# First FFN of a hybrid decoder layer: its last 14 chunks' gate and up as seven products, and weight sums issued from the opening on

## The chip, the cores and the metric

The kernel runs on one core of a Trainium2 chip (trn2). Its time is device microseconds (us), as a median over runs: 1370.82 us before the change, three runs from 1370.68 to 1373.19. The engines are named as in the profile: PE is the tensor engine (PEld its weight loads), DVE the vector engine, ACT the scalar engine, POOL the GpSimd engine, SP the sync engine, which here issues most of the DMAs. A "q" behind a name (SPq, POOLq) is that engine's queue of DMAs.

## The reference

One step of a macaron layer on 512 prompt tokens and 8 decode tokens, together 520 tokens, at width D = 1024, all in float32:

```python
def half_ffn(x, g, w_gate, w_up, w_down):        # D_FF = 2816
    h = rmsnorm(x, g)
    return x + 0.5 * ((silu(h @ w_gate) * (h @ w_up)) @ w_down)

x = half_ffn(x, ...)                 # first FFN
x = x + mixer(rmsnorm(x), ...)       # gated short convolution and sparse attention, merged by gates
x = half_ffn(x, ...)                 # second FFN
y = rmsnorm(x)
```

The mixer also reads paged caches for the 8 decode sequences (rows gathered by a page table), writes new cache rows, and returns the window state shifted by one row (`win_kv_sample`, 8 x 511 rows: one copy of 4088 KB).

## The kernel before

**Tokens and products.** The activations stand transposed in SBUF: 8 blocks of 128 features by 520 tokens. The tokens are two halves of 260 (HT), called low and high. A float32 product is made of three matmuls: weights and activations are each split into a high half in fp32r (`whi`, `xh`) and the rest (`wlo`, `xl`), and `whi*xh + whi*xl + wlo*xh` is summed in PSUM. A *unit* is 128 output rows over all 520 tokens: 8 blocks of input x 3 x 2 token halves = 48 matmuls of 128x128 by 260 (`unit`, L2134). Half units in the mixer's branch stage take only 4 blocks of input.

**Weights of a classic unit.** SP loads two units' weights at a time (1 MB) into one of two buffers `raw`. ACT copies the high half to one of four slots of `whi` (`hi`, L904) once the unit that used the slot four units before is done. POOL subtracts and writes the low half (`lo`, L744). PE waits for `lo_done`. PSUM has eight banks, four pairs; a unit takes the next pair once it has been emptied (`acc_free`).

**First FFN.** D_FF is 22 chunks of 128. Gate and up units alternate in pairs: 12 chunks (24 units), then 8 down units over these 12 chunks, then 10 chunks and 8 down units: 60 units, all classic. DVE multiplies each bank by the tokens' scale, ACT takes the silu, DVE multiplies gate and up and splits the product (`hh` by ACT, `hl` by DVE, L1411); for each down unit DVE adds half the bank to the residual `xT` (L1418) and, in the second pass, ACT and DVE prepare and split the new x for the mixer.

**Second FFN.** It already takes gate and up of two chunks over all tokens in seven products instead of eight: a scheme of Strassen's kind over (low, high tokens) and (first, second half of the input). Per group of two chunks the products are g1, S2, g2, S3, S1, u2, S4, each 2 x 4 x 3 = 24 matmuls of 260 columns (`product`, L2481). Four of the seven weights are sums and differences of quarters of `w_gate` and `w_up` (S1 to S4); they don't depend on the activations and are made in DRAM (`weight_sum1` to `weight_sum4`). Three of the operands are sums over the tokens' halves. The chunks go in three passes of 8, 8 and 6, each followed by 4 pairs of down units (`down_pair`, L2504). Weights go through a ring of six slots (L701, 512 KB a load): ACT makes the high half (`hi6`, L1211), DVE the low half (`lo6`, L1836), four loads ahead. POOL does nothing there.

**How the weight sums are made.** For each slice of two chunks POOL issues eight DMAs of 512 KB from DRAM to DRAM: four plain copies (`copied`, L802) and four that accumulate (`added`, L808), in steps of eight (`sums_step`, L811), where a round's additions work on what earlier rounds copied or added. At the start of each round POOL waits until all that it issued has landed. The 11 slices, 88 DMAs, are issued beside the units of the first FFN and the mixer's first stage, one behind each even unit's `lo` and two behind each odd one's, except beside the first FFN's last nine units.

**The opening.** Before the first FFN the kernel compresses the gathered cache rows of the 8 decode sequences, one batch each 15.78 us. POOL gathers batch b by an indirect DMA (L735) as soon as the batch before the previous one has been turned by PE; the gathered batch is needed by PE one period later. Beside that POOL makes row sums of x (L774 to L782).

**Between the first FFN and the mixer.** SP issues in order: the first FFN's loads, the copy of the window state (L601), a small copy of the convolution state, then the mixer's loads (L616, L618), two of which may be in flight before a `raw` buffer has to come free. The mixer has 23 units of input projection (M1), the attention, 32 units of branch projections (M3, four full units and four half units in turn) and 8 of output projection (M4).

Of the kernel before, what the change touches and what calls it, by code (L numbers as in the profile page):

```python
# [62 lines left out]
KB = DFC - KA  # L63


FFN_UNITS = 2 * DFC + 2 * DC
# [4 lines left out]
U_END = U_F2 + FFN_UNITS  # L71
# [6 lines left out]
G_ST = [DC, DC + 1 + FFN_UNITS, U_F2 + DC + 2]  # L78
OFF_F1, OFF_M, OFF_F2 = DC + 1, DC + 2, DC + 3
F2_G0 = U_F2 + OFF_M  # L80


def phase_of(u):

    for base in (U_F1, U_F2):
        if base <= u < base + FFN_UNITS:
            v = u - base
            return DC if v < 24 else KA if v < 32 else DC if v < 52 else KB
    if U_M3 <= u < U_M4:
        return DC if (u - U_M3) % 8 < 4 else 4  # L90
    return DC


def group(u):
    return u + (OFF_F1 if u < U_M1 else OFF_M if u < U_F2 else OFF_F2)
# [27 lines left out]
F2_CHUNKS = (8, 8, 6)  # L123
F2_GROUPS = (4, 4, 3)
PRODUCTS = ("g1", "S2", "g2", "S3", "S1", "u2", "S4")
FIRST_PRODUCTS = ("g1", "S1", "g2", "S2", "S3", "u2", "S4")
EMPTIED = ("S2", "g2", "S3", "S1", "u2", "S4")
FIRST_EMPTIED = ("S2", "S3", "S1", "g2", "u2", "S4")
RING6 = 6
SLICES = DFC // 2  # L130
AHEAD = 4


def products(ph, gr):
    return FIRST_PRODUCTS if (ph, gr) == (0, 0) else PRODUCTS


def f2_base(ph):
    return sum(7 * F2_GROUPS[q] + 2 * DC // 2 for q in range(ph))


def f2_load(ph, gr, name):
    return f2_base(ph) + 7 * gr + products(ph, gr).index(name)


def f2_down(ph, dp, q):
    return f2_base(ph) + 7 * F2_GROUPS[ph] + 2 * dp + q


F2_LOADS = f2_base(3)  # L150


def f2_group(ph, gr):
    return sum(F2_GROUPS[:ph]) + gr


def f2_emptied(ph, gr, name):

    order = FIRST_EMPTIED if (ph, gr) == (0, 0) else EMPTIED
    return 6 * f2_group(ph, gr) + order.index(name) + 1  # L160


def down_k(ph, q):
    return min(4, F2_CHUNKS[ph] - 4 * q)


def ring_k(n):

    for ph in range(3):
        r = n - f2_base(ph) - 7 * F2_GROUPS[ph]  # L170
        if 0 <= r < DC:
            return down_k(ph, r % 2)
    return 4


def down_emptied(ph, d):
    return 2 * (DC * ph + d) + 1
# [6 lines left out]
def build(nc, a):  # L184

    with ExitStack() as ctx:
# [79 lines left out]
        hh = at("hh", A0, [P, KA, T], F32R)  # L266
        hl = at("hl", A0 + HB, [P, KA, T], F32R)
# [103 lines left out]
        gd = at("gd", C0 + 1024 + 2 * CHB, [P, T])  # L371
# [3 lines left out]
        gs = at("gs", C0 + 1024 + 2 * CHB, [P, 2, T])  # L375
        nu = at("nu", C0 + 1024 + 4 * CHB, [P, 2, T])
# [7 lines left out]
        def split6(t, n, k=4):  # L384

            s = n % RING6
            if s < 2:
                return t[:, 2 * s:2 * s + 2, 8:8 + k, :]
            return t[:, (U_M4 + s + 2) % WS, 0:8, :].rearrange("p (e k) n -> p e k n", e=2)[:, :, 0:k, :]

        def weight6(t, n, e, k):

            s = n % RING6
            return t[:, 2 * s + e, 8 + k, :] if s < 2 else t[:, (U_M4 + s + 2) % WS, 4 * e + k, :]

        gate2, up2, down2 = a["ffn2_w_gate"][0], a["ffn2_w_up"][0], a["ffn2_w_down"][0]
        sums = [nc.dram_tensor(f"weight_sum{k + 1}", (DC // 2 * P, DFF), F32, kind="Internal").ap() for k in range(4)]
# [3 lines left out]
        def pair_of(g):  # L401

            t = g - group(U_M1)
            return (6, 0, 2)[(t - 16) % 3] if 16 <= t < 23 else 2 * (g % WS)
# [12 lines left out]
        def halves(xt, n):  # L417
# [56 lines left out]
        hi6_done, lo6_done, down_half, s1_done, g2n_ready, down_ev, x2_done = map(  # L474
            sem, ("ring_hi", "ring_lo", "down_half_done", "s1_done", "gate_n2_ready", "down_emptied", "ffn2_x_done"))

        def lo6_wait(eng, n):

            eng.wait_ge(lo6_done, n + 1)
# [71 lines left out]
        def _(sp):  # L551
# [12 lines left out]
            for t, n in ((cmask, "c_cmask"), (tri, "c_tri"), (valid, "c_valid"), (mcs, "c_mcs"), (e16, "c_e16"),  # L564
                         (e8, "c_e8"), (cs, "c_cs")):
                sp.dma_start(t[:], a[n]).then_inc(const_loaded, 16)
# [8 lines left out]
            def ffn_loads(n0, gate, up, down):  # L575
                for first, k, iters in ((0, KA, KA // 2), (KA, KB, KB // 2)):
                    for m in range(2):
                        slot_free(n0 + m)
                        sp.dma_start(raw[(n0 + m) % 2][:, 0:DC, :], (gate, up)[m][:, :, first * P:(first + 2) * P])\
                            .then_inc(raw_loaded[(n0 + m) % 2], 16)  # L580
                    with sp.Fori(1, iters) as i:
                        for m in range(2):
                            src = (gate, up)[m][:, :, first * P:][:, :, bass.ds(i * (2 * P), 2 * P)]
                            slot_free(n0 + m, i, 4)
                            sp.dma_start(raw[(n0 + m) % 2][:, 0:DC, :], src).then_inc(raw_loaded[(n0 + m) % 2], 16)
                    n0 += 2 * iters
                    rows_ = down[first * P:(first + k) * P, :].rearrange("(k p) n -> p k n", p=P)
                    for m in range(4):
                        slot_free(n0 + m)
                        sp.dma_start(raw[(n0 + m) % 2][:, 0:k, :], rows_[:, :, 2 * P * m:2 * P * (m + 1)])\  # L590
                            .then_inc(raw_loaded[(n0 + m) % 2], 16)
                    n0 += 4
# [6 lines left out]
            ffn_loads(L_F1, kview(a["ffn1_w_gate"][0]), kview(a["ffn1_w_up"][0]), a["ffn1_w_down"][0])  # L599
# [86 lines left out]
            for m in range(4):  # L686
# [3 lines left out]
            half_rows = {"g1": gate2[0:DCV], "g2": gate2[DCV:D], "u2": up2[DCV:D],  # L690
                         "S1": sums[0], "S2": sums[1], "S3": sums[2], "S4": sums[3]}

            def load6(n, src, k=4):

                if n < 2:
                    sp.wait_ge(lo_done, U_M4)
                elif n < RING6:
                    sp.wait_ge(lo_done, U_M4 + (6 if n < 4 else 8))
                else:
                    lo6_wait(sp, n - RING6)  # L700
                sp.dma_start(raw6(n, k), src).then_inc(ring_loaded[n % RING6], 16)  # L701

            sp.wait_ge(sums_added, 16 * 4 * SLICES)
            first_chunk = 0
            for ph in range(3):
                for gr in range(F2_GROUPS[ph]):
                    c0 = (first_chunk + 2 * gr) * P
                    for name in products(ph, gr):
                        load6(f2_load(ph, gr, name), kview(half_rows[name])[:, :, c0:c0 + 2 * P])
                for dp in range(DC // 2):  # L710
                    for q in range(2):
                        r0, k = (first_chunk + 4 * q) * P, down_k(ph, q)
                        load6(f2_down(ph, dp, q), kview(down2[r0:r0 + k * P])[:, :, 2 * P * dp:2 * P * (dp + 1)], k)
# [1895 lines left out]
```

## Time and profile before

| | |
|---|---|
| median of three runs | 1370.82 us (1370.68 to 1373.19) |
| the profiled execution | 1373.05 us, of it the span 1371.2 us |
| PE, PEld | 1336.0 us (97%), 1280.0 us (93%) |
| DVE | 725.3 us (53%) |
| ACT | 568.7 us (41%) |
| POOL | 457.7 us (33%) |
| DMA | 215.45 MB, mean 157 GB/s |

The table gives each engine's busy time and its share of the span in one profiled execution. Issuing DMAs and waiting aren't counted as busy. A row of a timeline is one instruction, or several of the same kind: start, length, engine, line, operation, what it writes and reads, and in brackets how long the engine had been idle before it and who ended that. The chain of waits is followed back from the last instruction to what released each step, so a long piece of one engine in it means that nothing else held the kernel up there. In the windows view each engine has its busy time with the number of instructions in brackets, in the order PE, PEld, DVE, ACT, POOL; then come PE's granted clock as a share of full speed, the mean busy share of the DMA engines, and GB/s.

### The profile page before, as it was taken

Reading aid. Unit: us, or ns where it says so; the run is one execution under the profiler, and the core shown is the slowest. Engines: PE = TensorE matmul, PEld = TensorE weight load, DVE = VectorE, ACT = ScalarE, POOL = GpSimd, SP = SyncE. Lnnn points to the kernel's source line nnn. Section 1 sums busy time; section 2 is a strip of 40 time slices with the busy share of each in tenths; the row PEclk is TensorE's granted clock in tenths of the full one; section 3 lists DMA queues with packets and bytes.
Section 4 is the critical chain, followed back from the end, with each engine's and each line's share of the span. In section 5 each row is a group of like instructions: output and inputs, shape, how many; then the busy total and the mean of one; then the engine's idle time right before and its main releaser. Section 6 shows DMA issues by size and latency. Waiting matters only on the chain.

```text
span 1371.2 us, 26793 instructions
## 1 busy us (share of the span) xinstructions
PE 1336.0 (97%) x11340; PEld 1280.0 (93%) x11340; DVE 725.3 (53%) x1121; ACT 568.7 (41%) x891; POOL 457.7 (33%) x305
## 2 busy tenths in 40 slices
PE   5999999999999999999999999999999999999998
PEld 5999899999999999999865569999999999999997
DVE  4777333340023266746667752222797746764763
ACT  5767622231122321222467754333555413442444
POOL 4430365575466544653035435444300000000000
PEclk9999999999999999999999999999999999999999
DMA  8631177897788754984444343323445534652521
GB/s 298 226 123 62 55 234 210 228 254 166 168 227 224 191 200 153 216 186 117 140 156 176 133 139 93 93 92 108 154 124 167 172 119 130 198 159 88 177 70 63
DMA packets 164183, 215.45 MB, mean 157 GB/s; under 512 B 7206, under 2 KB 153354, under 8 KB 161860
## 3 DMA queue, kind: packets, MB, share of 16 engines
q1 hardware_dynamic: 131852, 134.48, 31.3%
q0 software_dynamic: 32016, 79.70, 21.9%
q8 instruction: 62, 1.02, 0.3%
q14 instruction: 21, 0.17, 0.0%
q10 hardware_dynamic: 232, 0.09, 0.0%
HBM read 210.49 MB, written 54.09 MB: 193 GB/s over the span
## 4 chain that ended last, share of the span: by engine, by line
PE 90%; DVE 3%; ACT 3%; DMA 1%; POOL 1%; issue 1%; SPq 0%; ACTq 0%; DVEq 0%
PE bank L2134 50%; PE bank L2481 15%; PE bank L2504 9%; PE bank L2071 6%; PE bank L1996 4%; DMA w<-w_cmpv 1%; PE bank L2260 1%; POOL sm L848 1%; PE bank L2287 1%; ACT sm L1092 1%; PE bank L2333 1%; ACT XT1h L947 0%; PE bank L2318 0%; ACT XT0h L947 0%; DVE kt L1642 0%
## 5 line engine op out<-in xcount | busy, mean ns | idle before, releaser
L744 POOL TENSOR_TENSOR wlo<-raw,whi 128x1024 fp32r<-128x1024 f32 (+3 forms) x121 | 295.2, 2441 | 346.7 <-ACT whi L904 342.1
L904 ACT ACTIVATE whi<-raw 128x1024 fp32r<-128x1024 f32 (+3 forms) x122 | 127.3, 1046 | 409.9 <-PE bank L2134 403.8
L2134 PE MATMUL bank<-xh,whi 128*128 128x260 f32 x1312 | 265.7, 284 | 0.4 <-DVE vcS L1321 0.4
L2134 PE MATMUL bank<-xh,wlo 128*128 128x260 f32 x1312 | 264.8, 284 | 0.0
L2134 PE MATMUL bank<-xl,whi 128*128 128x260 f32 x1312 | 264.4, 283 | 0.0
L2134 PEld LDWEIGHTS bank<-xh,whi 128*128 128x128 f32 x1312 | 203.1, 189 | 1.1 <-DVE vcS L1321 0.5
L2134 PEld LDWEIGHTS bank<-xh,wlo 128*128 128x128 f32 x1312 | 202.7, 189 | 0.0
L2134 PEld LDWEIGHTS bank<-xl,whi 128*128 128x128 f32 x1312 | 202.2, 189 | 0.0
L1211 ACT ACTIVATE whi<-raw 128x1024 fp32r<-128x1024 f32 (+1 forms) x101 | 101.3, 1033 | 75.9 <-PE bank L2504 56.9
L1836 DVE TENSOR_TENSOR wlo<-raw,whi 128x1024 fp32r<-128x1024 f32 (+1 forms) x101 | 120.1, 1198 | 22.3 <-ACT whi L1211 22.3
L1404 DVE TENSOR_TENSOR tmp<-bank,rr 128x520 f32<-128x520 f32 x44 | 30.8, 700 | 148.5 <-PE bank L2134 148.4
L2481 PE MATMUL bank<-th,whi 128*128 128x260 f32 x264 | 74.6, 282 | 0.0
L2481 PE MATMUL bank<-tl,whi 128*128 128x260 f32 x264 | 74.4, 282 | 0.0
L2481 PE MATMUL bank<-th,wlo 128*128 128x260 f32 x264 | 74.4, 282 | 0.0
L2504 PE MATMUL bank<-h2h,whi 128*128 128x260 f32 x352 | 71.0, 283 | 0.0
L2134 PE MATMUL bank<-hl,whi 128*128 128x260 f32 x352 | 70.9, 283 | 0.0
L2504 PE MATMUL bank<-h2h,wlo 128*128 128x260 f32 x352 | 70.9, 283 | 0.0
L2134 PE MATMUL bank<-hh,wlo 128*128 128x260 f32 x352 | 70.8, 282 | 0.0
L2504 PE MATMUL bank<-h2l,whi 128*128 128x260 f32 x352 | 70.8, 282 | 0.0
L2134 PE MATMUL bank<-hh,whi 128*128 128x260 f32 x352 | 70.7, 282 | 0.0
L1314 DVE TENSOR_TENSOR XT0l<-bank,XT0h 64x512 fp32r<-64x512 f32 x64 | 44.1, 689 | 26.2 <-ACT XT0h L947 25.4
L848 POOL TENSOR_SCALAR sm<-sm,fct 128x512 f32<-128x512 f32 (+3 forms) x32 | 38.7, 1219 | 48.7 <-DVE fct L1677 48.4
(424 smaller groups left out, 3081.9 us busy)
## 6 DMA issues: line engine op xcount, KB each, us to landing
raw<-weight_sum SPq DMA_DIRECT2D x44, 512.0 KB, 3.9
raw<-w_mix_in SPq DMA_DIRECT2D x17, 1024.0 KB, 5.4
weight_sum<-ffn_w_up POOLq DMA_DIRECT2D x33, 512.0 KB, 8.0
weight_sum<-ffn_w_gate POOLq DMA_DIRECT2D x33, 512.0 KB, 5.2
raw<-ffn_w_gate SPq DMA_DIRECT2D x11, 1024.0 KB, 6.5
raw<-ffn_w_up SPq DMA_DIRECT2D x11, 1024.0 KB, 7.5
weight_sum<-weight_sum POOLq DMA_DIRECT2D x22, 512.0 KB, 7.8
raw<-ffn_w_gate SPq DMA_DIRECT2D x22, 512.0 KB, 4.1
```

Of the source, the lines that this page charges most:

```text
L744: pool.tensor_tensor(tile(wlo, w, k, u), raw_tile(u), tile(whi, w, k, u).bitcast(F32), ALU.subtract)\
L848: pool.tensor_scalar(v, v, fct[:, 0, i:i + 1], None, ALU.mult).then_inc(big_p, 1)
L904: act.activation(dst, src, ACT.Copy).then_inc(hi_done, 1)
L1211: act.activation(split6(whi, n, k), raw6(n, k).rearrange("p k (e n) -> p e k n", e=2), ACT.Copy).then_inc(hi6_done, 1)
L1314: ins = tt(dst, src, hi_.bitcast(F32), ALU.subtract)
L1404: tt(two(dst[:, :]), acc(g), two(rr[:, :]), ALU.mult).then_inc(acc_free, 1)
L1836: tt(split6(wlo, n, k), raw6(n, k).rearrange("p k (e n) -> p e k n", e=2), split6(whi, n, k).bitcast(F32), ALU.subtract)\
L1996: return pe.transpose(dst, src, ident[0:n, 0:n])
L2071: ins = pe.matmul(hid, w[:, kk, j, :], x[kk][b % 2][:, s, r:r + NCMP, :].rearrange("p c g -> p (c g)"), start=(s + r + n == 0), stop=(s == ...
L2134: ins = pe.matmul(acc(g)[:, h, :], w[:, u % WS, c, :], x[:, h * HT:(h + 1) * HT], start=(c == 0 and n == 0), stop=(c == k - 1 and n == 2))
L2481: ins = pe.matmul(bank[:, k0 + e, 0:HT], weight6(w, n, e, k), x[:, k, :], start=(open_ and k == 0 and m == 0), stop=(k == 3 and m == 2), s ...
L2504: ins = pe.matmul(bank[:, k0 + 2 * e + h, 0:HT], weight6(w, n, e, k), x[:, c, h * HT:(h + 1) * HT], start=(c == 0 and m == 0), stop=(q == ...
```

## The change

The first FFN takes its first 8 chunks as before (16 gate and up units, then 8 down units over these 8 chunks, `first_part`), and the other 14 chunks as the second FFN does: 7 groups of seven products, in passes of 8 and 6 chunks with 4 down pairs behind each. The functions of the second FFN now take a stage number `st` (0 or 1) and serve both; stage 0 has N1 = 65 loads through the ring. The seven products' sums over the tokens are made by DVE (`token_sums`) and split by ACT (`turned_sums`) beside the 8 classic down units. In the last pass the new x is prepared and split for the mixer block by block, behind each down block.

```diff
+PHASES = ((8, 6), (8, 8, 6))
+ST_FIRST = (F1_FIRST, 0)
+SLICES = tuple((DFC - c) // 2 for c in ST_FIRST)
...
 # PE
+            first_part(last_compressed)
+            pe.wait_ge(x2_done, 6)
+            for ph in range(2):
+                for gr in range(groups(0, ph)):
+                    for name in products(0, ph, gr):
+                        product(0, ph, gr, name)
+                for dp in range(DC // 2):
+                    down_pair(0, ph, dp)
...
 # DVE
+            first_part()
+            token_sums(0)
+            token_sums(1)
+            ms.did(ts(nrr[:, :], rr[:, :], -0.5, None, ALU.mult))
+            for d in range(DC):
+                g = group(U_M1 - DC + d)
+                dve.wait_ge(grp_done, g + 1)
+                stt(two(xT[:, d, :]), acc(g), 0.5, two(xT[:, d, :]), ALU.mult, ALU.add).then_inc(acc_free, 1)
+                if d in (2, 3, 5, 6):
+                    lo6(0, d - (2 if d < 4 else 3))
...
+                down_part(0, ph, prep if ph == 1 else None)
...
+            def token_sums(k):
+                for c in range(4):
+                    t = tmp[7][:, 0:HT]
+                    ms.wait()
+                    if k == 0:
+                        ms.did(ts(t, xT[:, c, high], gain(c), None, ALU.mult))
+                        ms.wait()
+                        ms.did(stt(u1f[:, c, :], xT[:, c, low], gain(c), t, ALU.mult, ALU.subtract))
+                        ms.wait()
+                        ins = stt(u2f[:, c, :], xT[:, c + 4, high], gain(c + 4), u1f[:, c, :], ALU.mult, ALU.add)
+                    else:
+                        ms.did(ts(t, xT[:, c + 4, high], gain(c + 4), None, ALU.mult))
+                        ms.did(stt(u4f[:, c, :], xT[:, c + 4, low], gain(c + 4), u2h[:, c, :].bitcast(F32), ALU.mult, ALU.subtract))
+                        ms.wait()
+                        ms.did(stt(xlf[:, c, high], xT[:, c, high], gain(c), t, ALU.mult, ALU.subtract))
+                        ins = tt(u4f[:, c, :], u4f[:, c, :], u2l[:, c, :].bitcast(F32), ALU.subtract)
...
+                dve.wait_ge(x2_done, 3 * k + 2)
+                if k == 0:
+                    ms.did(tt(u1l[:, :, :], u1f[:, :, :], u1h[:, :, :].bitcast(F32), ALU.subtract))
+                    tt(u2l[:, :, :], u2f[:, :, :], u2h[:, :, :].bitcast(F32), ALU.subtract).then_inc(x2_done, 1)
+                    dve.wait_ge(x2_done, 3)
...
 # ACT, beside the 8 classic down units
+            for d in range(DC):
+                if d < 4:
+                    hi(U_M1 - 4 + d)
+                if d == 1:
+                    turned_sums(0)
+                if d == 2:
+                    turned_sums(1)
+                if d in (1, 2):
+                    hi6(0, d - 1)
...
 # SP
+            first_loads(kview(gate_[0]), kview(up_[0]), down_[0])
...
+                            if name[0] == "S" and first_chunk + gr == 0:
+                                sp.wait_ge(sums_added, 16 * 4 * (SLICES[0] + SLICES[1] * st))
...
+            stage_loads(0)
+            lo6_wait(sp, 0, N1 - 1)
+            sp.wait_ge(h_ready, H0[1])
+            sp.dma_start(cs[:], a["c_cs"]).then_inc(const_loaded, 16)
 
             sp.dma_start(a["win_kv_sample"][0, :, 0:SEQ - 1], a["state_win_kv"][0, :, 1:SEQ]).then_inc(win_s, 16)
```

The weight sums are now 7 slices for the first FFN and 11 for the second, 56 and 88 DMAs. The order within a round and the wait at its start stay. `sums_steps(st, n)` issues the next n of a stage's DMAs; SP waits for the first FFN's sums ahead of its first load of an S weight. POOL places them so:

```diff
             for b in range(2, DB):
                 pool.wait_ge(xt_tp, 8 * (b - 1))
                 gather(XC[b % 2], 0, b, xc_loaded[b % 2])
...
                 if b < 7:
                     row_sums(b - 2)
+                sums_steps(0, 4)
...
-            for u in range(U_F1, U_M3 - 1):
+            for k in range(12, 16):
+                pool.wait_ge(hid_done, k)
+                sums_steps(0, 3)
+            for u in range(U_F1, U_M1):
                 lo(u)
-                for _ in range(0 if U_M1 - 9 <= u < U_M1 else 2 if u % 2 else 1):
-                    sums_step(step)
-                    step += 1
...
+                sums_steps(0, 1 if u < 16 else 2)
+            for ph in range(len(PHASES[0])):
+                for dp in range(DC // 2):
+                    for q in range(2):
+                        lo6_wait(pool, 0, down_at(0, ph, dp, q))
+                        if ph == 0 or dp < 2:
+                            sums_steps(1, 2)
+            for u in range(U_M1, U_M3 - 1):
+                lo(u)
+                sums_steps(1, 1)
...
-            for j in range(1, 8):
-                lo(U_M3 + j)
-            with pool.Fori(1, 4) as i:
-                for j in range(8):
-                    lo(U_M3 + j, i, 8)
+            for u in range(U_M3 + 1, U_M4):
+                lo(u)
+                if u >= U_M3 + 4:
+                    sums_steps(1, 2)
```

Besides, the table of cosines is loaded behind the first FFN, the statistics' matmul waits for all earlier banks (`acc_free >= g`, before `g - WS + 1`), a few scratch tiles are placed anew, and what the loops of the second FFN counted is now counted by functions of the stage.

## Rows read from the trace of the kernel before

**Rows 1.** DMA view, whole run: queues; issues (xcount, KB each, us to landing).
```profile
q0 software_dynamic: 32016, 79.70, 21.9%
...
weight_sum<-ffn_w_up POOLq DMA_DIRECT2D x33, 512.0 KB, 8.0
weight_sum<-ffn_w_gate POOLq DMA_DIRECT2D x33, 512.0 KB, 5.2
...
raw<-ffn_w_up SPq DMA_DIRECT2D x11, 1024.0 KB, 7.5
...
XC<-cache_cmp_kv,idx POOLq DMA_INDIRECT x8, 8.7
```

**Rows 2.** Chain of waits, whole run: start us, us, what; three rows.
```profile
163.29 377.68 PE bank L2134 x3144
...
1135.78 80.43 PE bank L2481 x672
...
1322.69 34.63 PE bank L2504 x288
```

**Rows 3.** Groups by form, DVE, 955 to 1040 us: busy us, mean ns.
```profile
L1836 DVE TENSOR_TENSOR wlo<-raw,whi 128x1024 fp32r<-128x1024 f32 x15 | 18.2, 1216 | 2.4 <-ACT whi L1211 2.4
...
L1868 DVE TENSOR_TENSOR tf<-b2f,tf 128x260 f32<-128x260 f32 x4 | 1.7, 429 | 0.1
```

**Rows 4.** Timeline 294.9 to 299.2 us: start us, us, engine, line.
```profile
294.97 3.50 POOL L744 TENSOR_TENSOR wlo<-raw,whi 128x1536 fp32r<-128x1536 f32 x1 [1.12 <-ACT whi L904]
...
295.70 3.32 DVE L1411 TENSOR_TENSOR hl<-tmp,hh 128x520 f32 x1 [0.83 <-ACT hh L1008]
```

**Rows 5.** Timeline of ACT, 958 to 1036 us.
```profile
969.96 1.04 ACT L1211 ACTIVATE whi<-raw 128x1024 fp32r<-128x1024 f32 x1
```

**Rows 6.** Timeline of SP's queue, 140 to 700 us.
```profile
488.21 0.85 SPq L601 DMA_DIRECT2D win_kv_sample<-state_win_kv  x1
...
502.19 15.36 SPq L616 DMA_DIRECT2D raw<-w_mix_in  x4
```

**Rows 7.** DMA view, issues of 502 to 503 us.
```profile
raw<-w_mix_in SPq DMA_DIRECT2D x2, 512.0 KB, 13.1
```

**Rows 8.** Groups by line, whole run: busy us, mean ns.
```profile
L744 POOL TENSOR_TENSOR wlo<-raw,whi 128x1024 fp32r<-128x1024 f32 (+3 forms) x121 | 295.2, 2441 | 346.7 <-ACT whi L904 342.1 <-DMA weight_sum<-ffn_w_gate 4.2
...
L808 POOL DMA_DIRECT2D weight_sum<-ffn_w_up x22 | 24.7, 1211 | 0.0
...
L808 POOL DMA_DIRECT2D weight_sum<-weight_sum x22 | 23.6, 1126 | 15.0 <-DMA weight_sum<-ffn_w_gate 15.0
...
L802 POOL DMA_DIRECT2D weight_sum<-ffn_w_gate x33 | 20.8, 633 | 1.2 <-issue 1.2
...
L1978 DVE TENSOR_TENSOR gd<-bank,nrr 128x520 f32<-128x520 f32 x24 | 16.8, 699 | 55.8 <-PE bank L2504 55.7
```

**Rows 9.** Timeline of POOL, 59 to 76 us.
```profile
75.00 0.97 POOL L735 DMA_INDIRECT XC<-cache_cmp_kv,idx  x1 [9.30 <-PE bank L1996]
```

**Rows 10.** Windows view, opening and branch stage (last: PE clock, DMA share, GB/s).
```profile
59.22:75.00 15.78, 15.78 (x138) 15.47 (x137) 11.62 (x19) 11.11 (x19) 6.07 (x9) 1.00 0.36 133
823.14:957.17 134.03, 134.03 (x1106) 134.03 (x1107) 36.86 (x46) 49.96 (x63) 62.78 (x33) 0.99 0.30 92
```

**Rows 11.** DMA view, 580 to 610 us in 40 slices: GB/s.
```profile
GB/s 209 100 171 322 384 375 257 199 201 193 197 201 198 195 197 199 176 128 261 365 389 251 15 0 0 0 0 0 0 0 0 0 0 0 66 248 370 382 357 245
```

**Rows 12.** Timeline of POOL, 815 to 960 us.
```profile
880.53 2.38 POOL L744 TENSOR_TENSOR wlo<-raw,whi 128x1024 fp32r<-128x1024 f32 x1 [2.03 <-ACT whi L904]
```

**Rows 13.** Timeline of PE, 1033 to 1035 us.
```profile
1033.27 0.36 PE L2481 MATMUL bank<-b2h,whi 128*128 128x260 f32 x1 [2.96 <-ACT s L1263]
...
1034.52 0.42 PE L2481 MATMUL bank<-b2h,whi 128*128 128x260 f32 x1
1034.74 0.42 PE L2481 MATMUL bank<-b2l,whi 128*128 128x260 f32 x1
```

**Rows 14.** Windows view, start of the second FFN; columns as above.
```profile
1033.20:1038.00 4.80, 4.73 (x27) 4.76 (x28) 4.35 (x6) 2.77 (x3) 0.00 (x0) 0.64 0.54 145
```

More of the change, by code:

```diff
@@ L70 @@
 U_F2 = U_M4 + 8
-U_END = U_F2 + FFN_UNITS
 L_F1, L_M1 = 0, FFN_UNITS // 2
@@ L138, in f2_base @@
[L138 to L164, printed above, removed]
@@ L689, in _ @@
                     .then_inc(raw_loaded[(L_M4 + m) % 2], 16)
[L690 to L713, printed above, removed]
-                first_chunk += F2_CHUNKS[ph]
+            stage_loads(1)
             for t in range(QT + 1):
@@ new lines, in turned_sums @@
+            def turned_sums(k):
+                for c in range(2):
+                    (one, dst), (two_, dst2) = ((u1f, u1h), (u2f, u2h)) if k == 0 else ((xlf[:, k1, high], xh[:, k1, high]), (u4f, u4h))
+                    if c == 0:
+                        act.wait_ge(x2_done, 3 * k + 1)
+                        act.activation(dst[:, :, :], one[:, :, :], ACT.Copy)
+                    else:
+                        act.activation(dst2[:, :, :], two_[:, :, :], ACT.Copy).then_inc(x2_done, 1)
@@ new lines, in down_part @@
+            def down_part(st, ph, after):
+                for dp in range(DC // 2):
+                    for q in range(2):
+                        n = down_at(st, ph, dp, q)
+                        if dp == 0 and q == 0:
+                            h2_low(st, ph, groups(st, ph) - 1, high)
+                        next_lo(st, n)
+                    for e in range(2):
+                        down_half_of(st, ph, dp, e, n, after == prep)
+                        if after is prep:
+                            dve.wait_ge(down_ev, added_at(st, ph, 2 * dp + e))
+                            prep(1, 2 * dp + e)
+                        elif after and 2 * dp + e > 1:
+                            after(2 * dp + e - 1)
@@ L1425, in _ @@
+            ms.wait()
+            for ph in range(2):
+                for gr in range(groups(0, ph)):
+                    seven(0, ph, gr)
+                down_part(0, ph, prep if ph == 1 else None)
             stats(1)
-            ms = Steps(dve, m_step)
             for k in range(2):
@@ L1963, in _ @@
[L1963 to L1982 removed]
+                for gr in range(groups(1, ph)):
+                    seven(1, ph, gr)
@@ L2511, in _ @@
             for ph in range(3):
-                for gr in range(F2_GROUPS[ph]):
-                    for name in products(ph, gr):
-                        product(ph, gr, name)
+                for gr in range(groups(1, ph)):
+                    for name in products(1, ph, gr):
+                        product(1, ph, gr, name)
                         if name == "S1" and (ph, gr) == (0, 0):
```

750 lines of the change are left out of this document (395 added, 355 removed).

## The prediction

> **What bounds the kernel now.** I read the page first, then the chain of waits, then the stages in order of time. The tensor engine (PE) is busy 97% of the span, and the chain of waits is nearly all PE: three long runs of matmuls stand in it with no gap [rows 2]. Divided out, the pace is the same everywhere: 377.68 us / 3144 = 0.1201 us in the first FFN, 80.43 / 672 = 0.1197 us in the seven products of the second FFN, 34.63 / 288 = 0.1202 us in its down products. So a matmul left out on this path is worth 0.120 us, and any new wait of PE costs its whole length. What has to be read for the change is therefore each place where PE might now wait. The profiled execution took 1373.05 us (span 1371.2 and 1.85 around it), 2.2 above the median of the runs, 1370.82; differences go from the one to the other unchanged.
>
> **Matmuls.** Gate and up of 14 chunks were 28 units of 48 matmuls, 1344; they become 7 groups of 7 products of 24, 1176. The down products stay 22 x 48. So 168 fewer, 168 x 0.120 = **-20.2 us**. This needs the new stage to run at 0.120 as the second FFN does [rows 2]. Per group of 20.2 us the vector engine (DVE) has 7 low halves of 1.2 us [rows 3] and some 13 operations of 0.7 us, 17.5 in all: covered there, so costed at nothing here.
>
> **First seam: the token sums.** Call T the start of the first classic down unit. DVE makes the four sums of tokens before it empties a single down bank. PE has four bank pairs, so its fifth down unit, at T + 4 x 5.77 = T + 23.1, waits for the first of them. The chain: the last h2l ends near T + 5. 12 operations on 128x260 at 0.43 us [rows 3] follow; then ScalarE (ACT) takes the high halves, two of 1.04 us [rows 5], but in its order only behind the weight piece that waits for the second down unit, so from T + 12.6 to 14.7. Two subtractions of 1.2 us (17.1), 16 operations of 0.43 (about 23.6), ACT again (25.7), two subtractions, the -0.5 scale and the first emptying (29.4). That is 6 us late with nothing in the way. In the way is POOL: an operation of DVE on two tensors in SBUF begun while POOL makes a low half stands until that ends (3.32 us in place of 0.70, ending 0.55 us behind POOL's) [rows 4], and POOL makes five of them, 2.44 us each [rows 8], between T + 6 and T + 26. If most of them collide it is 16. I take **+11** (6 to 16). Queued behind on DVE are all eight emptyings; ACT's later pieces wait too, which is inside the same delay.
>
> **Second seam: the mixer's first weights.** Call E the end of the new stage. SP now waits for the last split of the stage's ring before it issues the cos/sin table, the 4088 KB copy of the window state and then the mixer's first load. DVE makes that split behind the emptying and the squares of the first two of eight output blocks: E less three pairs (3 x 8.66 = 26.0), plus about 5.5 us of 0.7 us operations [rows 8] and two of 1.2, so near E - 18. In the profile the copy was issued at 488.21 [rows 6], and the two first mixer DMAs, issued at 502.2 and 502.6, landed 13.1 us later (median) [rows 7], 27.5 us after the copy; PE did not notice, because it had about 30 us left to do. Of the 27.5 about 2.5 was a larger load ahead of the copy. So the load now lands near E - 18 + 25 = E + 7; the high half on ACT (1.04) [rows 5] and the low half on POOL (2.44) [rows 8] come after: **+11** (6 if the copy goes faster alone, 14 with the second load sharing). ACT stands in that wait too, with two of the eight x splits queued behind it; PE needs those 4 to 5 us into its next unit, so they add nothing.
>
> **The opening.** Between the gathers POOL has 9.3 us of idle time a period [rows 9], into which four issues of 0.63 to 1.21 us go [rows 8]. The DMA share there is 0.36 of 15.78 us [rows 10]: 5.7 us a gather. Four sums of 2.3 us (below) make 14.9 of 15.78. A gather has a period until its first turn and needs 8.7 [rows 1], so a delay of 7 is hidden; two of the six periods also have a wait for landings in them, which I work out to make the gather's issue at most 3 us late. **0** (0 to 10). The last of the first FFN's 56 sums lands near T + 17, before its first use at T + 46.
>
> **The branch stage.** Of the second FFN's 88 sums 24 are issued beside the new stage and 22 beside the mixer's first units; there they have room. The other 42 go between the 5th and the 25th of the 32 units of the last mixer stage, two a unit. These units are half size every other four: 34.6 us for eight, 86.5 us for the 21. What a sum costs: POOL's queue took 21.9% of 1371.2 us [rows 1] = 300 us, less 17 gathers x 5.7, over 88 sums: 2.3 us of all 16 engines. From below: while only accumulating sums move, the rate is flat at 197 GB/s [rows 11], 2.66 us for 512 KB; a plain copy half of that; 23 and 19 of them make 86 us. The stage's own loads take 0.30 of the time [rows 10], 26 us. So 112 to 123 us of DMA in 86.5: 26 to 36 too much. POOL works in order, and at the start of each round of eight it waits until all has landed (7 rounds); behind that wait stand the low halves that PE needs. A landing takes 5.2 to 8.0 us [rows 1], so the queue runs dry for some 3 us each time, up to 20. Against it stands POOL's lead, three units at most (5 to 14 us), since a piece can only be split when the unit four before it is done. In the profile POOL already has 2.4 of each 2.88 us filled in the fast half [rows 12]. POOL's own round says the same: four low halves of 2.44 us and eight issues of 0.63 to 1.21 (7.2 in all) [rows 8] are 17.0, and the landing at its end 22 to 25, against 17.3 of PE. 26 + 20 - 14 = **+32**; the ends are 26 - 12 = 14 (all gaps filled) and 36 + 20 - 5 = 51.
>
> By the Trainium skill, DMA: Bandwidth & Descriptors, section Anatomy of one DMA, a DMA issued from GpSimd takes about 2 us plus its bytes at 436 GB/s: an estimate of 1.2 us of moving for 512 KB. With that eight sums would be 9.6 us a round, inside 17.3, and the 32 would go to about 0; this case's rows, 197 GB/s for the accumulating ones, say otherwise.
>
> **The clock.** Where PE idled 2.96 us at the second FFN's start, some matmuls behind ran 0.22 us apart in place of 0.12, the granted clock 0.64 over 4.8 us: part of it at the lower level, 1.2 GHz [rows 13, 14]. The 27 matmuls there took 4.73 us, not 27 x 0.120 = 3.24: 1.5 us lost. I forecast about seven such idle stretches: **+5** (0 to 10).
>
> Nothing comes back where sums leave the first FFN and the mixer: PE had no wait there [rows 2].
>
> Sum: -20.2 + 11 + 11 + 0 + 32 + 5 = +38.8, so 1373.05 + 38.8 = 1411.9 in the profile and 1370.82 + 38.8 = 1409.6 for the runs: **1410**.
>
> **Rivals.**
> - *The sums fit.* DMA takes sums and loads beside one another and POOL's lead covers the rest; only the seams remain: -20.2 + 11 + 11 + 3 = +4.8, 1376. For: the first FFN and the mixer hid 1.5 sums a unit without a wait of PE. Against: those units were 5.77 us, these average 4.3. Chance 0.15.
> - *Faster: transfers side by side.* The engines work on several transfers at once, so neither the mixer's load stands behind the copy nor POOL behind the sums. Then the second seam and the branch stage cost nothing: -20.2 + 11 + 1.5 = -7.7, 1363. It decides at the first mixer load: issued near E - 16, it must land within 12 us. For: the first FFN's 1 MB loads land in 7.5 us beside its sums [rows 1]. Against: 13.1 us behind the copy [rows 7], and the flat 197 GB/s. Chance 0.17.
> - *The opening tears, or the products don't keep pace.* Gathers 5 and 7 come late by 6 us each, or DVE overruns its 20.2 us by 1 to 2 us a group: 7 to 14 on top, 1421. The second is the case where the change does not do what it says. Against: 7 us of slack, and the second FFN's pace. Chance 0.10.
> - The forecast, 0.58, with its own range 1390 to 1434.
>
> **The numbers.** The main case and the last rival are slower (0.68), and so is 0.08 of the first; faster by over 0.2% (2.7 us, about what can be told from no change here) comes from the second, nearly whole (0.16), and the low end of the first (0.02): 0.18; within it 0.06; slower 0.76. Range 1360 to 1430: about 0.06 of the chance, the low end of the faster rival, lies below it, 0.09 above.
>
> **What would show it.** Right: in the branch stage POOL's longest waits are for weight_sum DMAs, and PE waits for POOL's low halves there, 14 us or more in all; PE idles 6 to 16 us once among the first FFN's first eight down units, waiting for DVE; PE idles before the mixer's first unit, POOL or ACT there waiting for the w_mix_in DMA; the new stage holds 0.120 us a matmul; gathers start at the same times. Wrong: a chain of PE alone through the branch stage, or the first mixer load landed before the last down product.

## The result, and the profile after

The changed kernel takes **1428.57 us** (median of four runs, 1426.29 to 1430.17) against 1370.95 before (the same runs as in the table of the kernel before and a fourth): a ratio of 1.0415, 95% interval 1.0397 to 1.0433, so 57.6 us slower. The profiled execution took 1430.17, its span is 1428.4.

The page first: engines, granted clock in 40 slices of the span, and DMA.

```profile
PE 1331.0 (93%) x11172; PEld 1273.5 (89%) x11172; DVE 825.5 (58%) x1264; ACT 595.3 (42%) x931; POOL 401.5 (28%) x325
...
PEclk9999999889999998999999999887999999999999
DMA  8989887536596588787534449996435544652521
...
q0 software_dynamic: 50832, 109.06, 30.9%
```

PE is busy 93% where it was 97%, with 168 matmuls fewer (11172 for 11340). The clock row falls below nine in slices 8 and 9 (250 to 321 us), 16 (536 to 571) and 26 to 28 (893 to 1000): the first seam, the second, and the branch stage. POOL's queue of DMAs now takes 30.9% of the engines' time, before 21.9% [rows 1].

Who let PE wait, from the view of PE's waits (us in total, times, longest us):

```profile
PE bank L2261 <- POOL wlo L776: 44.3, 7, 13.0
PE bank L2261 <- DVE xT L1636: 16.6, 1, 16.6
```

Neither row exists before. 16.6 us is one wait, at the first seam. Of the 44.3 us the longest but one, 11.48, is the second seam; the other six, 32.8 us, stand in the branch stage.

The chain of waits, three stretches (start us, us, what):

```profile
258.51 10.38 DVE tmp L1499
...
316.90 80.72 PE bank L2312 x672
397.62 46.13 PE bank L2335 x384
...
522.26 24.38 DMA raw<-w_mix_in
...
864.79 12.56 DMA weight_sum<-ffn_w_gate
...
889.26 12.18 DMA weight_sum<-ffn_w_gate
...
913.35 12.57 DMA weight_sum<-ffn_w_gate
```

The seven products run as the second FFN's do: 80.72 / 672 = 0.1201 us a matmul, against 0.1197 in [rows 2]; the down pairs 46.13 / 384 = 0.1201. The chain leaves PE in the three places that the prediction named: a token sum on DVE, the mixer's first load, and in the branch stage a landing of weight sums once a round: 12.2 to 12.6 us in the three rows here, 13.1 and 14.5 in the next two rounds.

The windows view of the places that lost time (PE, PEld, DVE, ACT, POOL busy; PE clock, DMA share, GB/s):

```profile
252.30:300.00 47.70, 31.10 (x247) 30.92 (x247) 37.99 (x43) 11.68 (x12) 15.76 (x7) 0.82 0.52 140
538.87:559.22 20.35, 8.87 (x54) 8.76 (x55) 7.45 (x6) 5.25 (x6) 9.96 (x7) 0.66 0.74 209
550.35:558.35 8.00, 8.00 (x49) 8.00 (x50) 5.53 (x6) 2.63 (x3) 6.68 (x5) 0.72 0.75 214
835.27:1014.67 179.40, 146.59 (x1106) 145.38 (x1107) 38.12 (x47) 47.79 (x64) 95.23 (x75) 0.88 0.82 192
```

Stage by stage, from the same views of both kernels:

| stretch | before, us | after, us | difference |
|---|---|---|---|
| up to the first FFN's first unit | 159.65 | 159.24 | -0.4 |
| first FFN, to PE's last matmul in it | 381.3 | 379.6 | -1.7 |
| from there to the mixer's second unit | 6.93 | 20.35 | +13.4 |
| mixer's first stage and attention | 275.2 | 276.1 | +0.8 |
| branch stage | 134.0 | 179.4 | +45.4 |
| the rest | 414.0 | 413.7 | -0.3 |

The differences add up to 57.2, that of the two spans. The -1.7 is -20.2 for the matmuls, +16.6 of waiting and some +1.9 of low clock behind it. The branch stage's 45.4 is 32.8 of waiting and 12.6 of matmuls at the lower level.

Why the first seam took 16.6: the timelines of DVE and POOL at its start (idle before, and who ended it, in brackets).

```profile
257.07 0.35 DVE L1499 TENSOR_SCALAR tmp<-xT,gn 128x260 f32<-128x260 f32 x1
...
258.51 10.37 DVE L1499 TENSOR_SCALAR tmp<-xT,gn 128x260 f32<-128x260 f32 x1
```
```profile
258.26 1.01 POOL L807 DMA_DIRECT2D weight_sum<-weight_sum  x1 [8.71 <-DMA weight_sum<-weight_sum]
258.92 9.79 POOL L776 TENSOR_TENSOR wlo<-raw,whi 128x1024 fp32r<-128x1024 f32 x4
```

A scaling of 128x260 takes 0.35 us elsewhere in this chain; the one begun at 258.51 took 10.37. POOL had waited 8.71 us for the first FFN's own weight sums to land and then made four low halves in a row, 9.79 us, which had piled up meanwhile; below they are called its heap. DVE's operation ended with the last of them. This is the collision of [rows 4], four deep.

### The profile page after: what moved, and what is told of

Read it like the earlier page. It is cut to its first block, busy times and chain, and to the rows that moved or that the text cites. A ratio compares the mean times of both kernels' runs of the same rounds, so it can differ in the third digit from the quotient of the medians.

```text
span 1428.4 us, 26585 instructions
## 1 busy us (share of the span) xinstructions
PE 1331.0 (93%) x11172; PEld 1273.5 (89%) x11172; DVE 825.5 (58%) x1264; ACT 595.3 (42%) x931; POOL 401.5 (28%) x325
## 3 DMA queue, kind: packets, MB, share of 16 engines
q0 software_dynamic: 50832, 109.06, 30.9%
## 4 chain that ended last, share of the span: by engine, by line
PE 74%; DMA 9%; POOL 6%; DVE 5%; ACT 3%; issue 1%; SPq 1%; ACTq 0%; DVEq 0%; POOLq 0%
PE bank L2312 24%; PE bank L2261 23%; PE bank L2335 13%; PE bank L2198 6%; DMA weight_sum<-ffn_w_gate 4%; PE bank L2123 4%; POOL wlo L776 3%; DMA raw<-w_mix_in 2%; POOL weight_sum L807 1%; DMA w<-w_cmpv 1%; PE bank L2448 1%; POOL sm L900 1%; DMA weight_sum<-ffn_w_up 1%; PE bank L2475 1%; DVE tmp L1499 1%
## 5 line engine op out<-in xcount | busy, mean ns | idle before, releaser
L776 POOL TENSOR_TENSOR wlo<-raw,whi 128x1024 fp32r<-128x1024 f32 (+1 forms) x85 | 210.9, 2526 | 171.8 <-ACT whi L956 171.7
L1063 ACT ACTIVATE whi<-raw 128x1024 fp32r<-128x1024 f32 (+1 forms) x166 | 166.2, 1031 | 146.3 <-PE bank L2335 85.1
L1527 DVE TENSOR_TENSOR wlo<-raw,whi 128x1024 fp32r<-128x1024 f32 (+1 forms) x166 | 196.7, 1194 | 37.5 <-ACT whi L1063 37.5
L2261 PE MATMUL bank<-xh,whi 128*128 128x260 f32 x864 | 180.1, 290 | 36.6 <-POOL wlo L776 36.2
L956 ACT ACTIVATE whi<-raw 128x1024 fp32r<-128x1024 f32 (+1 forms) x86 | 83.1, 977 | 268.7 <-PE bank L2261 150.4
L2261 PE MATMUL bank<-xl,whi 128*128 128x260 f32 x864 | 177.9, 288 | 0.0
L2261 PE MATMUL bank<-xh,wlo 128*128 128x260 f32 x864 | 177.5, 288 | 0.0
L2261 PEld LDWEIGHTS bank<-xh,wlo 128*128 128x128 f32 x864 | 137.0, 194 | 0.0
L2335 PEld LDWEIGHTS bank<-h2l,whi 128*128 128x128 f32 x576 | 88.8, 188 | 0.0
L2335 PEld LDWEIGHTS bank<-h2h,wlo 128*128 128x128 f32 x576 | 88.8, 188 | 0.0
L2335 PEld LDWEIGHTS bank<-h2h,whi 128*128 128x128 f32 x576 | 88.6, 188 | 0.0
```

The costliest lines, as they stand in the source:

```text
L776: pool.tensor_tensor(tile(wlo, w, k, u), raw_tile(u), tile(whi, w, k, u).bitcast(F32), ALU.subtract)\
L956: act.activation(dst, src, ACT.Copy).then_inc(hi_done, 1)
L1063: act.activation(split6(st, whi, n, k), raw6(n, k).rearrange("p k (e n) -> p e k n", e=2), ACT.Copy).then_inc(hi6_done, 1)
L1527: tt(split6(st, wlo, n, k), raw6(n, k).rearrange("p k (e n) -> p e k n", e=2), split6(st, whi, n, k).bitcast(F32), ALU.subtract)\
L2261: ins = pe.matmul(acc(g)[:, h, :], w[:, u % WS, c, :], x[:, h * HT:(h + 1) * HT], start=(c == 0 and n == 0), stop=(c == k - 1 and n == 2))
L2335: ins = pe.matmul(bank[:, k0 + 2 * e + h, 0:HT], weight6(st, w, n, e, k), x[:, c, h * HT:(h + 1) * HT], start=(c == 0 and m == 0), stop=(q ...
```

## The experiments

Times are medians beside the kernel before on the same chip; "the changed kernel" is 1428.6. The kernel before took 1371.0 us beside runs 1 to 4, 1372.6 beside runs 5 to 7 and 1373.0 beside runs 8 and 9, so a difference between runs of two groups, or to the changed kernel, is good to about 2 us. PE's waits are from each run's own view of waits.

**1. The wait at a round's start.** At a round's start POOL waits only for what was issued two rounds before (a semaphore for even rounds, one for odd). The additions therefore work on slices two rounds old, and behind the last copies come six rounds of additions alone in place of three. The edit, shortened:

```diff
-return 0 <= r - (3, 2, 1, 1, 0, 0, 0, 0)[q] < SLICES[st]
+return 0 <= r - (6, 4, 2, 2, 0, 0, 0, 0)[q] < SLICES[st]      # second FFN's sums
...
-if q == 0: pool.wait_ge(sums_copied, counts[0]); pool.wait_ge(sums_added, counts[1])
+if q == 0: pool.wait_ge(sums_copied[r % 2], counts[0][r % 2]); pool.wait_ge(sums_added[r % 2], counts[1][r % 2])
```

> The second FFN's weight sums keep their number and places, but at the start of a round of eight POOL waits only for what was issued two rounds earlier (the additions work on slices two rounds old). The changed kernel takes 1428.6 us; in its branch stage PE waits 32.8 us for POOL's low halves and loses some 12 us more at the lower clock. Theory (both the transfers and the wait at the round's start): a round there is 24.3 us, of which POOL waits 10.6; the DMA engines are idle 3 to 4 us of it, so the transfers alone need 20.5 us against PE's 17.3 for the same units. Without the wait an overrun of 3.2 us remains in each of five rounds, less POOL's lead: PE idles 5 to 17 us there, and 1395 to 1412 us in all. Rival 1, the transfers alone bind: no gain, 1424 to 1431. Rival 2, the wait alone binds: no idle time of PE left in that stage, 1381 to 1386.

Measured: 1410.1 us (1.0282 of before, 1.0265 to 1.0300), inside the theory's range and in neither rival's. The windows view of its branch stage, whole, 80 us of it and the 37 us behind them, and the DMA view of the 80:

```profile
833.70:993.85 160.15, 140.49 (x1122) 139.49 (x1122) 43.39 (x47) 47.82 (x64) 96.63 (x75) 0.94 0.94 215
845.00:925.00 80.00, 75.89 (x611) 75.50 (x610) 29.74 (x25) 24.81 (x32) 57.16 (x51) 0.96 1.13 278
925.00:962.00 37.00, 23.52 (x173) 23.11 (x172) 6.21 (x9) 7.49 (x10) 12.65 (x12) 0.82 1.18 212
```
```profile
DMA  9999999999999999999999999999999999999999
GB/s 292 379 354 365 252 213 218 230 242 239 238 249 380 398 391 214 182 197 236 236 206 244 371 402 402 315 246 240 238 239 230 198 238 381 405 396 237 186 205 239
```

The stage takes 160.2 us in place of 179.4. In the 80 us the DMA engines have no gap, and move 278 GB/s where the changed kernel moved 252 in the same 80; over the whole stage it is 215 against 192. So of the 45.4 us some 19 came from the wait at the round's start, in which the queue ran dry (13.1 of PE's waiting, 6.1 of clock), and 26 stay (19.7 and 6.5). PE idles 4.1 us in the 80 and 13.5 us in the 37 behind them. In the 80 us the chain of waits has two loads of weights that land 14.6 and 16.1 us after their issue (the median of such loads is 6.8 over the whole changed kernel, 12.9 in its branch stage), and then an addition:

```profile
845.92 14.64 DMA raw<-w_mix_in
...
883.41 16.12 DMA raw<-w_mix_in
...
924.60 24.54 DMA weight_sum<-ffn_w_up
```

An addition that lands 24.5 us after its issue is a backlog: the transfers don't fit in the time of PE's units, and POOL still waits 24 us in all for landings at the starts of the last rounds. The 26 is not a clean measure of the transfers alone, because the edit also moves three more additions into the stage (26 additions and 16 copies, before it 23 and 19).

**2. The same wait, first FFN's own sums only.** The edit is that of run 1 for the other stage.

> The same later wait, but for the first FFN's own sums alone. At the first seam (the eight classic down units) PE waits 16.6 us; there POOL waited 8.7 us for landings, then made four low halves in a row, 9.8 us, and one operation of DVE's token sums stood 10.4 us beside them. Theory 1 (POOL's heap of low halves is what makes the seam long): POOL is not late, the long operation is gone, smaller collisions remain; PE idles 6 to 9 us there, 1417 to 1422 in all. Theory 2 (DVE's and ACT's chain of 40 instructions is long by itself and low halves hit it wherever they fall): PE still idles 13 to 17 us, 1425 to 1430.

Measured: 1424.0 us (1.0384, 1.0363 to 1.0405). PE waits 10.8 us at the seam: between the two theories, so the time by itself decides nothing. The long operation is gone, as the first theory said: where the changed kernel had 10.37 us, the longest scaling of a token sum beside a low half now takes 2.37. POOL's heap was some 6 of the 16.6 us, and 10.8 stay without it.

**3. The first two token sums early.**

```diff
 def first_part():                     # DVE; ACT has turned_sums(0) in the same place
-    with dve.Fori(0, F1_FIRST // 2) as i: ...
+    with dve.Fori(0, 1) as i: ...
+    token_sums(0)
+    with dve.Fori(1, F1_FIRST // 2) as i: ...
 first_part()
-token_sums(0)
 token_sums(1)
```

> DVE makes the first two of the four token sums, and ACT their high halves, behind the first four units of the first FFN in place of behind the last gate and up unit. Theory (the seam is the chain of DVE from the last h2l to the first emptying, 36 us long, of which PE can wait for 20): the chain loses twelve small operations, a split and two subtractions, 20 us with the stall in it, so PE idles 0 to 4 us at the seam and the clock stays up: 1410 to 1415 in all. Rival 1 (the time is only moved: units 5 to 8 wait for banks or weights in the same measure): 1424 to 1430. Rival 2 (POOL's heap of four low halves now hits the remaining sums as hard): PE idles 8 to 12 us, 1420 to 1424.

Measured: 1416.9 us (1.0324, 1.0296 to 1.0352), a little above the theory's range; the wait that is left is 4.2 us, at its edge. Nothing came back elsewhere. What is left has the same sign as before: one token sum stood 8.06 us beside POOL's heap. The last four classic down units, 192 matmuls behind the wait, took 24.68 us, 1.6 more than at 0.120 each.

```profile
257.57 8.06 DVE tmp L1515
...
280.08 24.68 PE bank L2270 x192
```

**4. The mixer's first loads ahead of the window copy.**

```diff
+for k, m in enumerate(MIX_LOADS):
+    if k == 2:
     sp.dma_start(a["win_kv_sample"]..., a["state_win_kv"]...)
     sp.dma_start(a["conv_sample"]..., a["state_conv"]...)
-for k, m in enumerate(MIX_LOADS):
```

> SP issues the mixer's first two loads ahead of the 4088 KB copy of the window state and the small copy behind it; the table of cosines stays ahead of them. At the second seam PE waits 11.5 us and then runs its next unit in 8.0 us in place of 5.8. Theory (the load stood behind the copy in the queue: 24.4 us from issue to landing): issued at about 521 us it lands before 530, ahead of PE's last product at 538.9; no wait, 1413 to 1417 in all. Rival 1 (the issue behind the last split of the ring is too late by itself): PE still idles 5 us or more, 1420 to 1424. Rival 2 (the copy now delays the third and the fourth load, so PE waits later instead): 1422 to 1429, with a wait of PE in the mixer's units 5 to 8.

Measured: 1421.6 us (1.0368, 1.0343 to 1.0392): 7.0 gained of 13.4. The time lies in the first rival's range, but its mechanism falls: the first loads landed 7.0 us (median) after their issue, and PE did not wait for them. It waited three times behind. The timeline of PE, then DVE and POOL at the second and third wait:

```profile
545.17 0.50 PE L2262 MATMUL bank<-xh,whi 128*128 128x260 f32 x2 [1.94 <-DVE xl L1426]
...
555.18 0.51 PE L2262 MATMUL bank<-xh,whi 128*128 128x260 f32 x2 [2.39 <-POOL wlo L777]
...
570.28 0.50 PE L2262 MATMUL bank<-xh,whi 128*128 128x260 f32 x2 [3.30 <-DVE tmp L1666]
```
```profile
553.24 13.24 DVE L1649 TENSOR_TENSOR cs<-cs,rr 128x520 f32<-128x520 f32 x2
```
```profile
551.71 1.05 POOL L808 DMA_DIRECT2D weight_sum<-weight_sum  x1 [9.29 <-DMA weight_sum<-ffn_w_gate]
552.37 2.75 POOL L777 TENSOR_TENSOR wlo<-raw,whi 128x1024 fp32r<-128x1024 f32 x1
...
558.32 3.60 POOL L777 TENSOR_TENSOR wlo<-raw,whi 128x1024 fp32r<-128x1024 f32 x1
...
561.31 3.99 POOL L777 TENSOR_TENSOR wlo<-raw,whi 128x1024 fp32r<-128x1024 f32 x1
```

It is the first seam over again: POOL comes out of a wait of 9.29 us for landings, makes four low halves with sums issued between them, and two operations of DVE on the table of cosines take 13.24, which took 1.31 in the changed kernel:

```profile
565.44 1.31 DVE L1648 TENSOR_TENSOR cs<-cs,rr 128x520 f32<-128x520 f32 x2
```

PE's second wait is for one of those low halves, its third for a bank that DVE had not emptied. None of the three theories had this; the second rival was right that a wait comes later, wrong about whose.

**5. The branch stage's sums spread.**

```diff
 for ph in range(len(PHASES[0])):
+    for n in range(st_base(0, ph) + 1, st_base(0, ph) + 7 * groups(0, ph), 2):
+        lo6_wait(pool, 0, n)
+        sums_steps(1, 1)
...
 for u in range(U_M1, U_M3 - 1):
     lo(u)
-    sums_steps(1, 1)
+    sums_steps(1, 2 if u % 2 else 1)
...
-    if u >= U_M3 + 4: sums_steps(1, 2)
+    if 4 <= u - U_M3 < 11: sums_steps(1, 1)
```

> Of the 42 weight sums that the changed kernel issues in the branch stage only 7 stay there, one behind each of units 5 to 11. 24 go behind every second product load of the first FFN's new stage, 11 more beside the mixer's first 22 units (three per two units there). The wait at the start of a round stays. The branch stage took 179.4 us in the changed kernel and 134.0 before. Theory (the 42 sums are the whole of these 45 us, PE's waits and the clock after them): the stage falls to 134 to 140 us, and since the DMA engines have 0.46 of the new stage's product time and 0.2 of the mixer's first units free, the moved ones cost 0 to 8 us: 1383 to 1397 in all. Rival 1 (the transfers have no room anywhere: the ring's loads and the mixer's loads come late instead): 1400 to 1425. Rival 2 (the branch stage is slow for another reason, the loop written out or the loads): 1420 or more.

Measured: 1385.0 us (1.0090, 1.0073 to 1.0106), 43.6 less than the changed kernel: the theory. The branch stage is one run of PE again, as long as before, and the two seams stay as they were:

```profile
836.63 134.19 PE bank L2264 x1104
```
```profile
PE bank L2264 <- DVE xT L1639: 16.5, 1, 16.5
PE bank L2264 <- POOL wlo L776: 12.7, 1, 12.7
```

**6. Loads ahead of the copy, and the later wait** (edits 4 and 1).

> The mixer's first two loads ahead of the window copy, as in the run before, and the later wait for the second FFN's sums. With the order of loads alone the time fell 7.0 us: PE's 11.5 us wait was gone, but PE waited 1.9 + 2.4 + 3.3 us behind it, where POOL had come out of a wait of 9.3 us for landings with four low halves to make in a row, and two operations of DVE stood 13.2 us beside them. The later wait alone gave 1410.1. Theory (the wait for landings makes the heap, the heap makes the stall): together the seam's idle time is 0 to 3 us, 1395 to 1399 in all. Rival 1 (the heap comes from the loads that now land together, not from the wait): both gains only add, 1402 to 1405. Rival 2 (the copy beside the mixer's third load takes the gain): over 1406.

Measured: 1399.1 us (1.0197, 1.0180 to 1.0214), 29.5 less than the changed kernel, where the two edits alone gave 18.5 and 7.0. The waits of 2.4 and 3.3 us are gone, 1.9 for the split of x stays, and the two operations on the cosines take 1.31 again. So the wait for landings made the heap.

**7. All four edits.** The later wait for both FFNs' sums (runs 1 and 2 as one edit), and the edits of runs 3, 4 and 5.

> All four edits together: the weight sums spread as in the run before the last, the later wait for both FFNs' sums, the first two token sums behind the first four units, the mixer's first loads ahead of the window copy. Theory (the seven products are worth their 168 matmuls, 20.2 us, and all that the changed kernel lost lies in the places that these edits touch): no wait of PE over 3 us that the kernel before hadn't, 1351 to 1360 us against 1371.0 before. Rival 1 (room is missing for the transfers, which now have no slack left): 1362 to 1375, with waits of PE for low halves or for the ring. Rival 2 (edits give one another's gains back, above all in the mixer's first units): over 1375.

Measured: **1354.0 us** (1352.8 to 1354.1) against 1372.6: 0.9863, 0.9846 to 0.9879. It beats both kernels. Its chain of waits, and the only new wait of PE in the places that had lost time:

```profile
162.83 135.75 PE bank L2295 x1128
298.58 80.72 PE bank L2346 x672
...
804.37 134.20 PE bank L2295 x1104
```
```profile
PE bank L2295 <- DVE xl L1454: 1.9, 1, 1.9
```

18.7 us gained against the 20.2 of the matmuls: with the waits gone, the change's arithmetic is worth what the prediction gave it.

**8. Run 7 without the later wait.**

> The four edits together less the later wait: sums spread, first two token sums early, mixer's first loads ahead of the copy, but POOL waits at each round's start for all that it issued, as in the changed kernel. All four gave 1354.0. Theory (a wait for landings still holds POOL up at both seams, with 10 us of landing in a round): PE idles 4 us at the first seam and 7 to 8 us at the second, as in the runs with one edit each, and pays 2 us of low clock behind each: 1364 to 1372. Rival (with the sums spread the landings come in time, the later wait was needed in the branch stage alone): 1353 to 1358.

Measured: 1371.9 us, 0.9988 of before (0.9975 to 1.0001): the upper edge of the theory. PE waits again at both seams:

```profile
PE bank L2274 <- DVE xT L1649: 4.3, 1, 4.3
...
PE bank L2274 <- DVE tmp L1678: 3.8, 2, 3.4
```

With 1.9 for the split of x and 3.3 for a low half at the second seam that is 13.3 us of waiting, 11.4 more than in run 7; the medians lie 17.9 apart, the two profiled spans 16.5 (1368.8 and 1352.3). The rest is the lower clock behind the waits, for the same matmuls kept PE busy 6.1 us longer, as the pages of run 7 and of this run show:

```profile
PE 1313.7 (97%) x11172; PEld 1257.2 (93%) x11172; DVE 831.1 (61%) x1264; ACT 596.3 (44%) x931; POOL 404.0 (30%) x325
PE 1319.8 (96%) x11172; PEld 1263.8 (92%) x11172; DVE 849.1 (62%) x1264; ACT 595.7 (44%) x931; POOL 403.4 (29%) x325
```

The whole gain of the seven products hangs on that wait.

**9. The first seam alone** (edits 2 and 3).

> The two edits of the first seam together: first two token sums behind the first four units, and the later wait for the first FFN's own sums; the rest as in the changed kernel. The one gave 1416.9 with 4.2 us of PE's idle time left at the seam, the other 1424.0 with 10.8. Theory (the chain of sums and POOL's heap are the whole of the 16.6 us): no idle time of PE between 250 and 300 us, 1409 to 1413 in all. Rival (the remaining sums and ACT's splits are too long by themselves): 3 to 4 us of idle time stay, 1414 to 1418.

Measured: 1407.6 us (1.0255, 1.0237 to 1.0272). PE has no idle time there, one run from 162.76 to 298.51 us:

```profile
162.76 135.75 PE bank L2291 x1128
```

In the profiles the seven products start 18.4 us earlier (298.51 for 316.90), 16.6 of waiting and 1.8 of clock. The median fell 21.0, below the range that I gave; 2.2 us of the difference stand in the branch stage, where PE waited 30.6 in place of 32.8. Why that stage was shorter was not followed.

## Why the prediction was right, and where its terms were off

The forecast was 1410, the chance of slower 0.76, the range 1360 to 1430; 1428.6 lies at its upper end. By its own steps, with the profiled difference of 57.2 against 38.8 forecast (two terms, the first seam and the clock, lie above their own ranges):

| step | forecast | measured |
|---|---|---|
| matmuls | -20.2 | -20.2 (new stage at 0.1201 us each) |
| first seam | +11 (6 to 16) | +16.6 |
| second seam | +11 (6 to 14) | +11.5 |
| opening | 0 | -0.4 |
| branch stage | +32 (14 to 51) | +32.8 |
| clock | +5 (0 to 10) | +16.4 (1.9 + 1.9 + 12.6) |

**Matmuls.** Right: the pace of the second FFN carried over, and run 7 shows the gain once the waits are taken away.

**First seam.** The place, the chain and the mechanism were right: the first emptying that PE wants comes late, DVE's operations stand beside POOL's low halves. The size was the case that I called "if most of them collide it is 16" and passed over for the middle. (The 16 operations of 0.43 in that chain end at T + 24.0, not 23.6, which adds 0.4 us.) What I did not see was why most collide: POOL comes there out of a wait for the own sums' last, nearly empty rounds, each with its wait for landings, and so makes four low halves at a stretch. Runs 2, 3 and 9 divide it: chain and heap each hold part, and it takes both edits for PE not to wait at all.

**Second seam.** Right in place and size: SP issued the copy at E - 18.8 (520.11) and the load behind it, which landed at E + 7.8; the step said E - 18 and E + 7.

```profile
520.11 0.86 SPq L657 DMA_DIRECT2D win_kv_sample<-state_win_kv  x1
...
521.77 22.94 SPq L672 DMA_DIRECT2D raw<-w_mix_in  x4
```

That with the load in time another wait would follow (run 4) was not in the prediction.

**Branch stage.** Right in place and sum; the parts of the sum were off, and that they met it so nearly is in part luck. A round of eight sums takes 24.3 us (the chain's landings end 877.4, 901.4 and 925.9), forecast 22 to 25 against PE's 17.3. The split was put as 26 of transfers, 20 of a dry queue and 14 of lead; run 1 takes most of the dry part away, and PE's waiting falls by 13.1, not 20. By the prediction 12 to 14 would be left with the gaps filled; run 1 has 19.7, some of it from its three additions more. Two rates stand in the DMA view of one round:

```profile
GB/s 172 208 193 205 206 238 244 241 236 239 241 234 241 320 362 395 408 413 408 403 388 401 410 410 365 221 82 26 0 0 0 36 110 188 202 197 139 72 167 190
```

About 195 to 245 GB/s, then near 400, as in [rows 11]. Going by the order of issue, the first are the additions and the second the copies that follow them. By the Trainium skill's figure of 436 GB/s (DMA: Bandwidth & Descriptors, Anatomy of one DMA) a round was estimated at 9.6 us of moving and would have fitted. This trace does not agree for the additions, which move at about half of that.

**Clock.** The term that was mis-sized, outside its own range: +5 was sized with one wait, whose 27 matmuls had lost 1.5 us [rows 14], at seven waits and less than that each; seven times 1.5 would have been 10.5. Measured are eight waits, and some 2 us behind each. The unit behind the second seam's wait took 8.00 us for 48 matmuls in place of 5.76, at a granted clock of 0.72, between the two levels of 1.2 and 2.4 GHz. In the branch stage a wait came each round, so 12.6 us of its 45.4 were matmuls that ran slowly. This is 11 of the 18 us by which the forecast was low; 6 more are the first seam.

**The rivals.** That the sums fit falls with the 32.8 us that PE waited in the branch stage and with the backlog of run 1. That transfers run side by side was to show in the mixer's first load, landed within 12 us: it took 24.4 behind the copy, and 7.0 ahead of it in run 4. The opening did not tear, though the DMA share of the period of [rows 10] rose from 0.36 to 0.79: a gather that was issued at 75.00 us before is issued at 74.57, and the first unit began 0.4 us earlier. The products kept their pace.

```profile
59.22:75.00 15.78, 15.78 (x138) 15.47 (x138) 11.63 (x19) 11.12 (x19) 9.60 (x13) 1.00 0.79 268
```

## What to carry to other kernels

An engine that makes the weights ready and also waits for transfers to land turns each wait into a heap of work, and here the heap held up the other engine's operations as well (10.4 us in one). Let such a wait look one round further back, so that it finds its transfers landed. This does so only where the transfers fit (run 7); where they don't, POOL waits later for the backlog (run 1). And when an engine that bounds the kernel is made to stand, count the slower clock behind the wait as well: here 16.4 us for 60.9 of waiting.

## What the runs showed of the hardware that was not expected

A short operation of DVE can stand far longer than one of POOL's: 10.37 us for an operation of 0.35 beside four low halves, and 13.24 for two beside four low halves with DMAs issued between them. The first is a scaling that reads one tensor; [rows 4] had shown it only of an operation on two. It does not always stand to the end: in run 3 such a scaling took 8.06 us beside a heap of 9.89 and ended before the fourth low half did.

The busy share of the DMA engines can go over 1 (1.13 and 1.18 in run 1), which I take for packets of several queues that overlap; this was not tested. So a share near 1 does not show that there is no gap: one round of the changed kernel (877.4 to 901.7 us) has 1.01 with some 2 us in it in which nothing moved. In run 1 engines busy in every slice of 80 us moved 278 GB/s in a mix of loads, copies and additions; the changed kernel moved 252 in the same 80.
